# A third mixer whose attention takes two heads at a time, with its output norm inside the loop and the convolution's layer norm beside it

## The chip, the cores and the metric

The kernel runs on one core of a Trainium2 chip. It is one launch of about 63,000 instructions on five engines: TensorE (PE, matrix products into the PSUM), VectorE (DVE), ScalarE (ACT, activation functions), GpSimd (POOL) and SyncE (SP, which issues the weight transfers). The metric is the device time of one execution in microseconds, less is better.

## What is computed

Three blocks follow each other on 512 tokens of 1024 channels; the change touches the mixer of the third one only. Cut to that mixer, in the names of the reference:

```python
u = h @ w_in
q, k, v, iq, ik, iw, ca, cg = jnp.split(u, split_pts, axis=-1)     # 8 heads of 64
...                                  # norm of q and k per head, partial rotation
attn = dsa_sparse_attention(q, k, v, iq, ik, iw)
conv = conformer_conv(ca, cg, w_dw, b_dw, g_conv_ln, b_conv_ln)
mixed = jnp.concatenate([rms_norm(attn, g_out_attn), rms_norm(conv, g_out_conv)], axis=-1)
x = x + gt1 * (mixed @ w_out)
```

The sparse attention goes in blocks of 128 queries. For each query an index score, a weighted sum of relu(iq . ik) over 8 index heads, picks the 128 best of the admissible keys; the softmax runs over the picked keys. The convolution is a causal depthwise one of 31 taps over 512 channels, then a layer norm over the channels, then silu.

## The kernel before

Everything lies transposed in SBUF: a tile is 128 channels by 512 tokens, and `arena[:, n, :]` is such a tile. PSUM has two groups of four banks of 512 columns, `gp` and `aux`. Each engine runs its own written order of instructions (`three_pe`, `three_act`, `three_dve`, `three_pool`), and semaphores tie them together; there is no planner. So an instruction that waits holds up everything behind it on its engine. `v(...)`, `a(...)` and `g(...)` issue an instruction and wait until it has ended; `tell` raises semaphores after that.

The attention (L1985 to L2085, used by the second block too) runs over 32 units, four blocks of 128 queries (`qb`) by eight heads, with (qb + 1) x 128 keys. For a unit PE multiplies queries by keys (64 rows of the array, L1999), adds the mask by a product with a unit matrix (L2001), transposes the chances in blocks of 128 (L2024) and multiplies values by them (64 columns of the array, L2008). DVE takes the maximum (L2064), scales it (L2068), and after the exponential takes the reciprocal of the sum (L2075) and normalises (L2077). ACT computes the exponential with its sum (L2048) and copies the transposes out (L2041). Scores run two units ahead, values one behind. `beside(u)` places other work between the units: on PE products for two of the four convolution tiles (`quad_products`, L2698, column groups of 32), on DVE the index selection of the last block (a round is L2916 and L2918, then nine steps in `select`), on ACT the bias of the two convolution tiles (L2825). The other two convolution tiles are summed tap by tap on DVE and on ACT with POOL (L2587).

All 32 units write their outputs to the four banks of `aux`, one half of 64 rows per head. After the last unit ACT copies the four banks out (L2832), DVE squares them (L2984), PE sums squares over the channels by products with ones (L2721), ACT takes the root (L492, L493), and DVE multiplies by it and by the gain (L2996). Behind that on the same engines, in turn, come the layer norm of the convolution (mean L2739, centring L2989, squares, a second root, scale and shift L1972 and L1974), silu (L2841), and its own norm (squares L2842, sums L2721, root, L598). The output projection `out3` (L2727) multiplies eight tiles, four of the attention and four of the convolution, by the weights: the attention halves of three output tiles first, then the sums of the convolution's norm, a fourth attention half, then, after the convolution's norm, all the rest.

## Time and profile before

| | us |
|---|---|
| median of the three runs (3328.88 to 3331.4) | 3331.13 |
| the profiled execution | 3344.26 |
| its span in the profile | 3342.5 |
| PE busy in the span | 3185.3 (95%) |
| DVE busy | 1574.2 (47%) |
| ACT busy | 1110.0 (33%) |
| POOL busy | 1172.6 (35%) |

Times inside the trace count from the start of the span. The mixer of the third block lies from about 2590 to 2980 us, its attention from 2818 to 2907 and its output projection to 2980. PE's busy share counts an instruction that waits for nothing but is in the array's pipeline; in the attention it says little, since products on half of the array count in full. An fp32 product appears in the trace as two passes, so "x8" stands for four of them.

### The profile page before, as it was taken

Reading aid. Unit: us, or ns where it says so; the run is one execution under the profiler, and the core shown is the slowest. Engines: PE = TensorE matmul, PEld = TensorE weight load, DVE = VectorE, ACT = ScalarE, POOL = GpSimd, SP = SyncE. Lnnn points to the kernel's source line nnn. Section 1 sums busy time; section 2 is a strip of 40 time slices with the busy share of each in tenths; the row PEclk is TensorE's granted clock in tenths of the full one; section 3 lists DMA queues with packets and bytes.
Section 4 is the critical chain, followed back from the end, with each engine's and each line's share of the span. In section 5 each row is a group of like instructions: output and inputs, shape, how many; then the busy total and the mean of one; then the engine's idle time right before and its main releaser. Section 6 shows DMA issues by size and latency. Waiting matters only on the chain.

```text
span 3342.5 us, 62930 instructions
## 1 busy us (share of the span) xinstructions
PE 3185.3 (95%) x25706; PEld 2418.5 (72%) x25706; DVE 1574.2 (47%) x2344; ACT 1110.0 (33%) x1562; POOL 1172.6 (35%) x603
## 2 busy tenths in 40 slices
PE   7999999979899999999999998989999899999999
PEld 5757888848688886777767866458887774448887
DVE  6755553185155555677331421445152567635060
ACT  5413343212433333443234313232222333522121
POOL 3333444414143421444434422014443255014443
PEclk9999999979899999999999999999999889999999
DMA  3212333313000001555423322113332122023333
GB/s 131 82 44 79 98 94 101 107 50 95 26 3 3 3 3 64 177 183 181 141 81 108 95 70 69 45 58 100 95 96 87 57 64 71 1 63 100 95 95 101
DMA packets 74611, 268.62 MB, mean 80 GB/s; under 512 B 8719, under 2 KB 8730, under 8 KB 74240
## 3 DMA queue, kind: packets, MB, share of 16 engines
q1 hardware_dynamic: 73536, 262.53, 24.7%
q0 software_dynamic: 896, 3.52, 0.3%
q8 instruction: 134, 2.20, 0.3%
q14 instruction: 45, 0.37, 0.0%
HBM read 261.71 MB, written 2.10 MB: 79 GB/s over the span
## 4 chain that ended last, share of the span: by engine, by line
PE 75%; issue 10%; DVE 7%; POOL 4%; ACT 3%; DMA 0%; POOLq 0%; DVEq 0%; SPq 0%; ACTq 0%
PE gp L388 53%; POOL w_low L357 4%; PE gp L1227 4%; PE gp L2194 2%; PE gp L314 2%; PE gp L2727 2%; PE aux L1357 1%; PE aux L1227 1%; PE gp L1999 1%; PE gp L2679 1%; PE aux L2008 1%; DVE arena L1679 1%; DVE aux L2894 1%; PE aux L1222 1%; PE aux L2627 1%
## 5 line engine op out<-in xcount | busy, mean ns | idle before, releaser
L357 POOL TENSOR_TENSOR w_low<-ring,w_high 128x1024 fp32r<-128x1024 f32 x397 | 956.0, 2409 | 1817.1 <-ACT w_high L326 1817.1
L326 ACT ACTIVATE w_high<-ring 128x1024 fp32r<-128x1024 f32 x397 | 420.1, 1059 | 1338.7 <-PE gp L388 1283.8
L388 PE MATMUL gp<-ffn_h,w_high 128*128 128x512 f32 x2432 | 757.7, 393 | 12.7 <-DVE ffn_h L418 5.1
L388 PEld LDWEIGHTS gp<-ffn_h,w_high 128*128 128x128 f32 x2432 | 455.1, 189 | 123.3 <-POOL w_low L357 12.6
L388 PE MATMUL gp<-ffn_h,w_low 128*128 128x512 f32 x1216 | 474.9, 391 | 0.0
L388 PE MATMUL gp<-ffn_high,w_high 128*128 128x512 f32 x928 | 362.2, 390 | 3.0 <-POOL w_low L357 2.9
L388 PE MATMUL gp<-ffn_low,w_high 128*128 128x512 f32 x864 | 336.8, 390 | 0.0
L388 PE MATMUL gp<-ffn_high,w_low 128*128 128x512 f32 x864 | 336.7, 390 | 0.0
L388 PEld LDWEIGHTS gp<-ffn_h,w_low 128*128 128x128 f32 x1216 | 229.2, 189 | 48.3
L2116 DVE TENSOR_TENSOR arena<-arena 128x512 f32<-128x512 f32 x64 | 152.5, 2383 | 200.7 <-ACTq L163 200.7
L388 PE MATMUL gp<-in_h,w_high 128*128 128x512 f32 x768 | 242.0, 397 | 4.4 <-DVE in_h L416 4.2
L388 PEld LDWEIGHTS gp<-ffn_high,w_high 128*128 128x128 f32 x928 | 174.6, 188 | 40.5 <-POOL w_low L357 3.7
L388 PEld LDWEIGHTS gp<-ffn_high,w_low 128*128 128x128 f32 x864 | 162.6, 188 | 34.1
L388 PEld LDWEIGHTS gp<-ffn_low,w_high 128*128 128x128 f32 x864 | 162.6, 188 | 33.3
L388 PEld LDWEIGHTS gp<-in_h,w_high 128*128 128x128 f32 x768 | 146.0, 191 | 38.4 <-issue 7.3
L388 PE MATMUL gp<-in_h,w_low 128*128 128x512 f32 x384 | 151.1, 394 | 0.0
L388 PE MATMUL gp<-hyena_high,w_high 128*128 128x512 f32 x320 | 130.0, 406 | 16.1 <-POOL w_low L357 13.7
L388 PE MATMUL gp<-hyena_high,w_low 128*128 128x512 f32 x320 | 126.6, 396 | 0.0
L1083 ACT ACTIVATE arena<-gp,par 128x512 f32<-128x512 f32 x88 | 68.1, 773 | 119.9 <-DVEq L163 119.9
L2861 DVE SCALAR_TENSOR_TENSOR X<-gp,par,X 128x512 f32<-128x512 f32 x24 | 18.0, 751 | 184.4 <-PE gp L388 152.6
L388 PE MATMUL gp<-h_low,w_high 128*128 128x512 f32 x256 | 101.6, 397 | 0.0
L646 DVE TENSOR_TENSOR X<-gp,X 128x512 f32<-128x512 f32 x16 | 11.1, 691 | 192.0 <-PE gp L388 192.0
(475 smaller groups left out, 5068.9 us busy)
## 6 DMA issues: line engine op xcount, KB each, us to landing
ring<-in_weights SPq DMA_DIRECT2D x437, 512.0 KB, 3.5
H<-in_ada SPq DMA_DIRECT2D x48, 512.0 KB, 4.2
arena<-arena SPq DMA_DIRECT2D x32, 67.5 KB, 2.0
X<-in_x SPq DMA_DIRECT2D x4, 512.0 KB, 7.2
out_x<-X SPq DMA_DIRECT2D x8, 256.0 KB, 3.0
arena<-in_sm POOLq DMA_DIRECT2D x1, 1024.0 KB, 5.0
cst<-in_cst SPq DMA_DIRECT2D x1, 756.0 KB, 9.5
arena<-in_hy_f_w POOLq DMA_DIRECT2D x1, 512.0 KB, 5.2
```

What stands on the lines that cost most here:

```text
L314: last = nc.tensor.matmul(gp[0:width, t.bank, :], ring[:, slab % RING, i * P:i * P + width], rhs(k, t), start=(k == 0), stop=(k == sum(kt) ...
L326: nc.scalar.activation(w_high[:, slab % PARTS, :], ring[:, slab % RING, :], ACT.Copy).then_inc(high_ready, 1)
L357: nc.gpsimd.tensor_tensor(w_low[:, slab % PARTS, :], ring[:, slab % RING, :], w_high[:, slab % PARTS, :], ALU.subtract).then_inc(low_ready, 1)
L388: last = nc.tensor.matmul(gp[:, t.bank, :], wt[:, slab % PARTS, w], x(k), start=(k == 0 and q == 0), stop=(k == sum(kt) - 1 and q == 2))
L1083: nc.scalar.activation(tmp, z, ACT.Identity, scale=ff_cols(layer, t, 1), bias=pcol("ff_conv_b", layer * 2 * F1T + t.idx)).then_inc(aff_rea ...
L1222: last = nc.tensor.matmul(out[h], lhsT[h], rhs[h], start=start, stop=True, skip_group_check=True)
L1227: return nc.tensor.matmul(out[HEADS[cols]], lhsT[HEADS[rows]], rhs[HEADS[rows]], start=start, stop=True, skip_group_check=True)
L1357: last = nc.tensor.matmul(out, XS[d][rows, half4(h, j)], const("eye64")[rows, :], start=True, stop=True, skip_group_check=True)
L1679: return nc.vector.scalar_tensor_tensor(out=arena[:, (wMA, wMB)[m % 2] + i if m < 3 else (wLA, wLB)[m % 2] + i, :], in0=arena[:, wXX + i, ...
L2116: v(nc.vector.tensor_tensor(f, f, f, ALU.mult))
L2194: last = nc.tensor.matmul(gp[:, t.bank, :], ring[:, slab % RING, t.j * P:(t.j + 1) * P], arena[:, bOUT + 2 * b + k, :], start=(k == 0), st ...
L2727: last = nc.tensor.matmul(gp[:, t.bank, :], ring[:, (st.slab0 + t.j) % RING, i * P:(i + 1) * P], arena[:, dAT + i, :], start=(i == 0), sto ...
```

## The change

The attention of the third block gets its own functions (`pairs_pe`, `pairs_act`, `pairs_dve`) over 16 pairs of heads; the second block keeps the old ones. In a pair the two score products go to the two halves of the array's rows one after the other, into two banks, and the two value products alternate between the two halves of its columns. One maximum, one small product and one reciprocal serve both heads. With up to 256 keys both heads are transposed into one bank and copied at once; with more, the second head's transposes wait for the copy of the first.

The outputs of a block of queries go to `aux[:, qb % 2, :]`. They are copied out after each block (`kept`), squared, summed, rooted and normalised inside the loop, at the pairs that the lists in `beside` name; only the last block's norm is left behind the loop.

The convolution's tiles are folded on POOL into one tile, so that a sum over the channels is one product with ones (`channel_sum`) and not four. Mean, centring (POOL), squares (ACT), their folding (POOL), root (ACT) and scaling (POOL) go beside the pairs; gain and shift of the layer norm become the scale and bias of silu's activation. The squares behind silu are folded on DVE. The quad products move to `aux` bank 3 and to other pairs.

```diff
-        QUAD_UNITS = {-1: (0, 1), **{u: (u + 2,) for u in range(0, 6)}, **{u: (u + 1,) for u in range(7, 15)}}
+        QUAD_PAIRS = {-1: (0, 1), 0: (2, 3, 4), 1: (5, 6, 7), 3: (8, 9, 10), 4: (11, 12, 13), 5: (14, 15)}
...
@@ three_pool
-            g.tell(cv_ready)
+            g(nc.gpsimd.tensor_tensor(CV_FOLD, y, arena[:, dCV + 1, :], ALU.add))
+            for i in range(2):
+                pool.wait_ge(cv_freed, CV_FREED0 + i + 1)
+                g(nc.gpsimd.tensor_tensor(CV_FOLD, CV_FOLD, arena[:, dCV + 2 + i, :], ALU.add))
+            g.tell(cv_folded)
+            pool.wait_ge(cv_stat, USED + 1)
+            for k in range(4):
+                nc.gpsimd.tensor_tensor(arena[:, dCV + k, :], arena[:, dCV + k, :], CV_MEAN, ALU.add).then_inc(ln_c, 1)
+            pool.wait_ge(cv_sq, USED + 1)
+            for k in range(1, 4):
+                pool.wait_ge(cv_sq, USED + k + 1)
+                g(nc.gpsimd.tensor_tensor(CV_SQ(k), CV_SQ(k), CV_SQ(k - 1), ALU.add))
+            g.tell(cv_folded)
+            pool.wait_ge(cv_stat, USED + 2)
+            for k in range(4):
+                nc.gpsimd.tensor_tensor(arena[:, dCV + k, :], arena[:, dCV + k, :], CV_ROOT, ALU.mult).then_inc(cl_ready, 1)
...
@@ three_pe
+            def beside_pairs(i):
+                quad_products(QUAD_PAIRS.get(i, ()))
+                if i in (6, 10, 14):
+                    head_squares_sum(pe, i // 4 - 1)
+                if i == 7:
+                    channel_sum(0, CV_FOLD)
+                if i == 11:
+                    channel_sum(1, CV_SQ(3))
...
@@ pairs_pe
+            def score(i):
...
+                for h in range(2):
+                    nc.tensor.matmul(gp[:, 2 * (i % 2) + h, 0:nk], arena[half(h), dQ + hp, q_cols(qb)],
+                                     arena[half(h), dK + hp, 0:nk], start=True, stop=False, skip_group_check=True)
+                for h in range(2):
+                    last = nc.tensor.matmul(gp[:, 2 * (i % 2) + h, lo:nk], mask3[:, 0, EYE], chosen, start=False, stop=True,
+                                            skip_group_check=True)
...
+            for i in range(PAIRS):
+                if i + 2 < PAIRS:
+                    score(i + 2)
+                turn(i, 0)
+                if qb_of(i) < 2:
+                    turn(i, 1)
+                if i:
+                    values(i - 1)
+                if qb_of(i) >= 2:
+                    turn(i, 1)
+                beside(i)
+            values(PAIRS - 1)
...
@@ out3_pe
-            pe.wait_ge(cv_ready, 4)
-            pe.wait_ge(dsa_out, 1)
-            for k in range(4):
-                last = nc.tensor.matmul(aux[:, 0, :], ones, arena[:, dCV + k, :], start=(k == 0), stop=(k == 3))
...
-            sums(1, arena_tiles(42))
-            sums(2, arena_tiles(46))
-            pe.wait_ge(an_ready, 4)
+            head_squares_sum(pe, 3)
+            pe.wait_ge(an_ready, 4 * 4)
             for t in tiles[0:RING - 1]:
                 attention_half(t)
-            sums(3, arena_tiles(46))
+            channel_sum(2, CV_SQ(3))
             attention_half(tiles[RING - 1])
...
@@ three_act, beside
+                if i in (4, 8, 12):
+                    kept(i // 4 - 1)
+                if i == 8:
+                    act.wait_ge(cv_sum, USED + 1)
+                    nc.scalar.activation(CV_MEAN, aux[:, 3, :], ACT.Copy, scale=-1.0 / 512).then_inc(cv_stat, 1)
+                if i in (9, 10):
+                    for k in (2 * i - 18, 2 * i - 17):
+                        act.wait_ge(ln_c, 2 + k)
+                        square(k, cv_sq)
+                if i in (7, 11, 15):
+                    head_norm_root(i // 4 - 1)
+                if i == 13:
+                    channel_root(1)
+
+            nc.scalar.preload_act_table_set("natural_log_exp_and_others")
+            pairs_act(act, beside)
+            kept(3)
+            head_norm_root(3)
             for k in range(4):
                 act.wait_ge(cl_ready, k + 1)
-                a(nc.scalar.activation(arena[:, dCV + k, :], arena[:, dCV + k, :], ACT.Silu))
...
+                a(nc.scalar.activation(arena[:, dCV + k, :], arena[:, dCV + k, :], ACT.Silu, scale=pcol("g_conv_ln3", k),
+                                       bias=pcol("b_conv_ln3", k)))
+                square(k, cv_silu)
+            nc.scalar.preload_act_table_set("natural_log_exp_and_others")
+            channel_root(2)
...
@@ three_dve
+            def beside(i):
+                if i < 5:
+                    rounds(3, 5 + 2 * i, 7 + 2 * i)
+                elif i < 8:
+                    select(3, range(3 * i - 15, 3 * i - 12))
+                if i in (5, 9, 13):
+                    head_squares(i // 4 - 1)
+                if i in (8, 12):
+                    head_norms(i // 4 - 2)
+
+            pairs_dve(dve, v, beside)
+            head_norms(2)
+            head_squares(3)
+            head_norms(3)
```

## Rows read from the trace of the kernel before

**Rows 1.** Chain of waits, attention's start; columns: start us, length us, what.

```profile
2820.19 1.28 ACT L2048
```

**Rows 2.** Chain of waits, from the last values to the projection.

```profile
2906.70 0.61 ACT arena L2832
...
2920.58 10.57 PE gp L2727 x24
2931.15 3.45 PE aux L2721 x8
2934.62 0.70 ACT root L492
...
2938.80 41.48 PE gp L2727 x96
```

**Rows 3.** Instructions in order of time, DVE, a unit of 128 keys.

```profile
2832.19 0.16 DVE L2075 RECIPROCAL root<-root 128x1 f32<-128x1 f32 x1
2832.39 0.29 DVE L2077 TENSOR_SCALAR arena<-arena,root 128x128 f32<-128x128 f32 x1
...
2832.74 0.29 DVE L2064 TENSOR_REDUCE root<-gp 128x1 f32<-128x128 f32 x1
...
2833.19 0.08 DVE L2916 MATCH_VALUE_LOAD arena<-arena 128x8 f32 x1
...
2834.70 0.16 DVE L2075 RECIPROCAL root<-root 128x1 f32<-128x1 f32 x1
```

**Rows 4.** Instructions in order of time, PE, a unit of 512 keys.

```profile
2896.45 1.12 PE L1999 MATMUL gp<-arena 64*128 64x512 f32 x2
...
2897.51 0.50 PE L2001 MATMUL gp<-sel,mask 128*128 128x512 f32 x1
...
2897.84 0.60 PE L2024 MATMUL gp<-cst,arena 128*128 128x128 f32 x4
...
2898.37 1.09 PE L2008 MATMUL aux<-arena 128*64 128x128 f32 x8
...
2899.39 1.12 PE L1999 MATMUL gp<-arena 64*128 64x512 f32 x2
```

**Rows 5.** PE in order of time: three index heads; chain: a quad step.

```profile
2672.20 1.13 PE L2627 MATMUL aux<-arena 64*128 64x256 f32 x6 [3.71 <-DVEq L163]
...
2831.06 0.99 PE gp L2698 x8
```

**Rows 6.** Groups by form, DVE, 2815 to 2907; columns as in the page's part 5.

```profile
L2064 DVE TENSOR_REDUCE root<-gp 128x1 f32<-128x512 f32 x8 | 5.5, 692 | 10.3 <-PE gp L2001 10.3
L2064 DVE TENSOR_REDUCE root<-gp 128x1 f32<-128x256 f32 x8 | 3.4, 422 | 3.9 <-PE gp L2001 3.9
```

**Rows 7.** Groups by form, ACT, 2815 to 2907.

```profile
L2048 ACT ACTIVATE arena<-gp,root,arena 128x512 f32<-128x512 f32 x8 | 6.2, 778 | 0.3 <-DVE root L2068 0.3
L2048 ACT ACTIVATE arena<-gp,root,arena 128x384 f32<-128x384 f32 x8 | 5.4, 671 | 0.9 <-DVE root L2068 0.5 <-ACT arena L2825 0.3
L2041 ACT ACTIVATE arena<-gp 128x384 f32<-128x384 f32 x8 | 3.9, 490 | 7.5 <-PE gp L2024 7.4
```

**Rows 8.** Instructions in order of time: POOL additions, and DVE and POOL at 2754.

```profile
2818.41 6.95 POOL L2587 TENSOR_TENSOR arena<-arena 128x512 f32<-128x512 f32 x5 [1.35 <-ACT arena L2809]
...
2754.13 2.42 DVE L2931 TENSOR_SCALAR arena<-arena 128x384 f32<-128x384 f32 x1
...
2753.96 2.38 POOL L357 TENSOR_TENSOR w_low<-ring,w_high 128x1024 fp32r<-128x1024 f32 x1 [1.07 <-ACT w_high L326]
```

**Rows 9.** Busy time by stretch; columns: stretch, length, five engines, granted clock, DMA.

```profile
2838.00:2842.00 4.00, 2.74 (x12) 1.13 (x16) 3.79 (x12) 2.36 (x7) 0.00 (x0) 0.87 0.00 0
2842.00:2844.00 2.00, 2.00 (x10) 0.50 (x2) 0.97 (x3) 0.00 (x0) 0.00 (x0) 0.50 0.01 4
2606.00:2626.00 20.00, 20.00 (x69) 17.40 (x68) 0.39 (x2) 2.19 (x5) 2.37 (x1) 0.50 0.07 27
2068.00:2084.00 16.00, 10.15 (x24) 3.18 (x24) 9.76 (x15) 4.86 (x8) 0.00 (x0) 1.00 0.00 0
```

More of the change, by code:

```diff
@@ L2687, in three_pe, with channel_sum @@
                 pe.wait_ge(drained[b], (STAGE["out3"].tile0 - b + BANKS - 1) // BANKS)
+            def channel_sum(n, src):
+                pe.wait_ge(cv_folded, USED + n + 1)
+                nc.tensor.matmul(aux[:, 3, :], ones, src, start=True, stop=True).then_inc(cv_sum, 1)
             def quad_products(steps):
@@ L2714, in out3_pe, with head_squares_sum @@
+        def head_squares_sum(pe, qb):
+            pe.wait_ge(dsa_sq, USED + qb + 1)
+            for hp in range(4):
+                last = nc.tensor.matmul(aux[:, qb % 2, 0:P], ones, AT_SQ(qb)[:, hp * P:(hp + 1) * P], start=(hp == 0),
+                                        stop=(hp == 3))
+            last.then_inc(dsa_sum, 1)
+        def out3_pe(pe, channel_sum):
             st = STAGE["out3"]
             tiles = list(loop_tiles(pe, st))
-            def sums(bank, src):
-                for k in range(4):
-                    n_pe.sq += 1
-                    pe.wait_ge(sq_ready, n_pe.sq)
-                    last = nc.tensor.matmul(aux[:, bank, :], ones, src(k), start=(k == 0), stop=(k == 3))
-                last.then_inc(sum_ready, 1)
-                n_pe.sums += 1
@@ L2848, in three_act, with pairs_act, exp, copy @@
                 split_stage_act(act, a, f"ff2{'ab'[i]}_3")
+        def pairs_act(act, beside):
+            def exp(i):
+                act.wait_ge(at_max, PAIR0 + i + 1)
+                if i >= 2:
+                    act.wait_ge(at_tr, PAIR0 + 2 * i - 2)
+                for h in range(2):
+                    nc.scalar.activation(arena[:, chances(i) + h, 0:nk_of(i)], gp[:, 2 * (i % 2) + h, 0:nk_of(i)], ACT.Exp,
+                                         bias=pair_stat(i, 1)[:, h:h + 1], scale=head_root(i, 1, h),
+                                         accum_out=pair_stat(i, 2)[:, h:h + 1]).then_inc(at_exp, 1)
+            def copy(i):
+                nk = nk_of(i)
+                if i >= 2:
+                    act.wait_ge(at_pv, PAIR0 + i - 1)
+                if qb_of(i) < 2:
+                    act.wait_ge(at_tr, PAIR0 + 2 * i + 2)
+                    nc.scalar.activation(arena[:, turned(i):turned(i) + 2, 0:nk],
+                                         aux[:, 2, 0:2 * nk].rearrange("p (h n) -> p h n", h=2), ACT.Copy).then_inc(at_pt, 2)
+                else:
+                    for h in range(2):
+                        act.wait_ge(at_tr, PAIR0 + 2 * i + h + 1)
+                        nc.scalar.activation(arena[:, turned(i) + h, 0:nk], aux[:, 2, 0:nk], ACT.Copy).then_inc(at_pt, 1)
+            exp(0)
+            for i in range(PAIRS):
+                if i + 1 < PAIRS:
+                    exp(i + 1)
+                copy(i)
+                beside(i)
@@ new lines, in pairs_dve, with maximum @@
+        def pairs_dve(dve, v, beside):
+            def maximum(i):
+                dve.wait_ge(at_score, PAIR0 + i + 1)
+                v(nc.vector.tensor_reduce(pair_stat(i, 0), gp[:, score_banks(i), 0:nk_of(i)], AX.X, ALU.max))
+                nc.vector.scalar_tensor_tensor(out=pair_stat(i, 1), in0=pair_stat(i, 0), scalar=-1.0, in1=head_root(i),
+                                               op0=ALU.mult, op1=ALU.mult).then_inc(at_max, 1)
+            maximum(0)
+            maximum(1)
+            for i in range(PAIRS):
+                dve.wait_ge(at_exp, PAIR0 + 2 * i + 2)
+                v(nc.vector.reciprocal(pair_stat(i, 3), pair_stat(i, 2)))
+                for h in range(2):
+                    p = arena[:, chances(i) + h, 0:nk_of(i)]
+                    nc.vector.tensor_scalar(p, p, pair_stat(i, 3)[:, h:h + 1], None, ALU.mult).then_inc(at_norm, 1)
+                if i + 2 < PAIRS:
+                    maximum(i + 2)
+                beside(i)
@@ L2951, in three_dve @@
             convolve(range(30, CONVK + 1))
-            v.tell(cv_ready, cv_own)
+            v.tell(cv_own)
             rotate(4)
@@ new lines, in head_norms, with beside @@
+            def head_norms(qb):
+                dve.wait_ge(dsa_root, USED + qb + 1)
+                for k in range(4):
+                    o = arena[:, dAT + k, q_cols(qb)]
+                    nc.vector.scalar_tensor_tensor(out=o, in0=o, scalar=pcol("g_out_attn3", k), in1=ROOT_AT[:, q_cols(qb)],
+                                                   op0=ALU.mult, op1=ALU.mult).then_inc(an_ready, 1)
+            def beside(i):
+                if i < 5:
[6 more added lines that the diff above has]
+                    head_norms(i // 4 - 2)
```

151 lines of the change are left out of this document (88 added, 63 removed).

## The prediction

> **What bounds the kernel now.** I read the page first for the whole, then the chain of waits from the last pass of the convolution taps to the end of the output projection, then the instructions in order of time inside the attention, then the groups by form. Two stretches matter.
>
> The attention of 32 units (one head, 128 queries each) starts its first exponential when the table load ends at 2821.47 [rows 1] and its last products are copied out at 2906.70 [rows 2]. In the first 16 units VectorE (DVE) sets the pace: from one reciprocal to the next it runs without a pause, 2834.70 - 2832.19 = 2.51 us a unit: reciprocal 0.20, normalising 0.35, the maximum with its small product 0.45 (0.29 of it the maximum), and one round of the index selection, 1.51 [rows 3]. In the last units TensorE (PE) sets it: a score of 512 keys, its mask, four transposes and the value products start at 2896.45, 2897.51, 2897.84 and 2898.37, and the next score at 2899.39, 2.94 us with no wait for anyone [rows 4].
>
> Then the tail. From 2906.70 PE waits, with sums between, until the normalised heads let the projection start at 2920.58, 13.9 us later [rows 2]. Four more sums of squares take 3.45 us of PE, and the projection goes on at 2938.80, 4.2 us after those sums end [rows 2].
>
> **The change, part by part.** Pair i is two heads; pairs 0 to 3 have 128 keys, 4 to 7 256, 8 to 11 384, 12 to 15 512.
>
> *The two halves of the array.* Six pass records of index products with 64 rows, heads alternating between the halves, take 1.13 us for 256 columns [rows 5]. One after the other they need more: 24 full passes of 512 columns take 10.57 [rows 2], 0.44 each, 0.22 at 256 columns, 1.32 for six. Side by side four slots are needed, 0.88 plus some 0.2 of start. Eight passes on quarter-width column groups take 0.99 us at 512 columns where in series they would take 3.5 [rows 5]. So I count a pair of scores, and a pair of value products, as one head's.
>
> PE per pair at 512 keys: score 1.06 as now, two masks 0.33 + 0.21, two turns of 0.53, values 1.02 [rows 4], in all 3.7 us; scaled by columns 2.9 at 384 and 2.1 at 256. Two heads now take 5.9, 4.7 and 3.6.
>
> *Pairs 0 to 7: DVE.* A pair saves against two units one reciprocal (0.20), and it takes one maximum of 256 elements, 0.422 [rows 6] plus the same 0.16 behind it, instead of two with their products, 0.90 [rows 3]. That is 5.02 - 0.20 - 0.32 = 4.5 us for a pair with its two rounds. The 16 steps of quad products, three a pair at 0.99 [rows 5], make PE 4.2 us there, under DVE. Pairs 2 to 4 take the maximum of 512 elements ahead, 0.692 instead of 0.422 [rows 6], and pair 4 normalises 256 keys: 4.7, 4.7 and 4.85. Pairs 5 to 7 have no rounds but nine selection steps, which I take at the 0.692 of a 512-wide pass but for the tiny one, 5.7 together, 0.7 of head squares, and some 2.0 each of softmax work: 3.95, 4.35, 4.1. Sum 4.45 + 4.45 + 4.7 + 4.7 + 4.85 + 12.4 = 35.6. The first pair's two exponentials end at 2822.4, since the table is loaded at the same point. Pair 8 is reached at 2858.0.
>
> *Pairs 8 to 15: ScalarE (ACT).* Here all of the queue counts: it runs the next pair's exponentials, copy 0, waits for the second turn (one bank for both), copy 1, and then what is now put beside it. At 384 keys two exponentials are 2 x 0.671 plus a read of the accumulator, about 1.5, the copies 0.49 each [rows 7], and the wait for the second turn about 0.6 (a turn's latency is 0.60 at 512 [rows 4]): 3.1. At 512 keys 1.75 + 0.60 + 0.72 + 0.60 = 3.7. Added beside it: copies of the outputs at pairs 8 and 12 (0.6 each, as the copy at 2906.70 [rows 2]), the channel mean 0.6, four squares of about 0.65, one root of 512 columns, two passes of 0.70, 1.4 (the first stands at 2934.62 [rows 2]) and one root of 128, about 0.8; 6.8 together. PE needs 2.9 and 3.7 a pair, so ACT is late next. ACT enters pair 8 at 2857.0. Seven pairs of exponentials 11.5, eight times copy, wait, copy 14.1, the additions 6.8, and 1.4 for two waits on PE (first turn of pair 8, and of pair 15) give 2890.8; the last values take 1.05 plus their semaphores: 2892.4, against 2906.7 now. **The loop gives 14.3.**
>
> If PE alone set these pairs, it would need 4 x 2.9 + 4 x 3.7 + 2.9 of moved sums = 29.3 instead of 34.5.
>
> *GpSimd (POOL).* Fourteen additions and products of 128x512, about 1.39 us each [rows 8], come into the loop: three folds, four centrings, three sums of squares, four scalings. ACT waits for the centrings before its squares: they would end at 2867.7, the first two at 2865.0, just ahead of ACT at 2865.4. The last scaling ends at 2890.2, and its silu comes at 2897. ACT's wait for them stands ahead of the next exponentials, so a late one moves every pair behind it.
>
> What DVE and POOL do to each other: a DVE operation on 384 elements of the normalising's kind (128 take it 0.29 [rows 3]) started at 2754.13 and took 2.42 us, ending 0.2 us after the POOL subtraction that ran from 2753.96 for 2.38 [rows 8]. The Trainium skill (SBUF — State Buffer, "Who interferes with whom") states the rule: the port pair that DVE and GpSimd share is an exclusive lock, so whichever starts second is blocked fully. By that rule every one of the fourteen operations could hold up one DVE operation for its whole length, and the loop would lose 14 x 1.39 = 19; the trace agrees that a whole operation's blocking occurs. By where the operations fall, only the first three lie in the stretch that DVE bounds, and in the ACT stretch a normalisation has over 1.5 us before its turn is wanted. So the price lies between 0 and 4.2; I take 1.
>
> *The tail.* Now only the last 128 queries are left: one copy 0.6, squares 0.7, four sums of 128 columns (0.86 + 0.2), a root of 128 columns (0.8), four products of 128 columns. Those take 0.69 each at 512 (4.18 less the root's 1.4, by four [rows 2]) and a 128-wide pass takes 0.29 [rows 3]; I take 0.31. With DVE's norm of the third block queued just ahead (1.2, ending 0.4 after the copy), the projection starts 4.8 us after the last values, where it takes 13.9. **Gain 9.1.** If the four products cost 0.69 each, 1.5 less.
>
> *The last sums.* Three DVE additions turn 3.45 us of sums into one of 0.86: **gain 2.6.** Silu with its table load and the squares (1.3 + 5.3 on ACT from 2896) and the additions end at 2903.4; PE comes to the sum at about 2907.7 after three half tiles of 10.57/3 each. So they are covered by 4 us. Without that cover they would cost up to 5. The 4.2 us from sum to norms stays, with the fourth half tile over it.
>
> *At no cost:* the removed centring and scale-and-shift of DVE lay under the tail counted above; SP's loads aren't moved.
>
> *The clock.* From 2842 to 2844 the granted clock is 0.50 (1.2 GHz), after a stretch in which PE was busy 2.74 of 4 us [rows 9]; this cost about 1.5 us, which the new order gets rid of, and may pay again. After pair 2, which has no quad products, PE is idle for some 3 us, and in the tail twice for 2. Between no fall and two falls of 2 us each, I take 1.
>
> **Sum:** 14.3 + 9.1 + 2.6 - 1 - 1 = 24, from 3344.3 (the profiled execution) to 3320. The median of the runs shown is 13 us lower; the gain carries over: 3331.1 - 24 = 3307.
>
> **Rivals.**
> *PE halves the clock for long.* From 2606 to 2626 it stays at 0.50 with PE busy all 20 us [rows 9], on full passes with short ones between. One such stretch in pairs 0 to 5 doubles 4.2 us of PE against DVE's 4.6, so each pair takes 8.4 and 20 us lose about 9: 3316. **The slower side** is this, kept through the whole loop: PE needs 29 us for the first eight pairs and 29 for the rest, at half clock 116 instead of 70, so 46 are lost against 24: 3353. It decides at 24 us of loss, some 37 us at 1.2 GHz. Against it: the same products in less time leave PE denser than in the present loop, which holds 2.4 GHz but for 3 us, and from 2068 to 2084 with PE busy 10.15 of 16 us the clock is 1.00 [rows 9].
> *The halves run one after the other.* Then score and values double: PE at 512 keys 3.7 + 1.7 = 5.4 against ACT's 4.3, 4.8 lost in four pairs, some 3 in pairs 4, 5 and 8 to 11: 3315. Against it stand rows 5.
> *ACT isn't the bound:* if its additions fit into its waits, PE's 29.3 holds: 3302.
> *POOL becomes the bound:* the centrings blocked by DVE as in rows 8 make ACT wait up to 1.4 each at pairs 9 and 10, and the folds up to 4.2: 3313.
>
> **How the numbers follow.** Forecast 0.60, 3307; POOL 0.10; a long stretch of the low clock 0.12, through the whole loop 0.03; halves in series 0.04; PE alone 0.08; nothing gained, because ACT or DVE waits in a circle that I don't see, 0.03. Range 3299 to 3318: PE alone and its small terms below, POOL, series and one clock stretch above. A measurement of this kernel tells about 0.2%, 6.7 us. Faster by more than that holds for all but the last two and a tail: 0.93; within 0.03; slower 0.04.
>
> **What would show it.** Right: last values near 2892, the projection 5 us later, DVE without idle time in pairs 0 to 4, ACT without in 8 to 13, one sum pass pair before the fourth half tile. Wrong: DVE or ACT idle there, waiting for POOL or PE; score records of a pair longer than one head's; a granted clock of 0.50 beyond 4 us; silu's sum late for the projection.

## The result, and the profile after

The changed kernel takes 3320.17 us in the median of its runs (3303.27 to 3324.91), the kernel before 3331.13 beside it; the ratio is 0.9951, with an interval of 0.9936 to 0.9965. By the ratio that is 16 us less (12 to 21): 0.9951 x 3331.13 = 3314.8, inside the range of 3299 to 3318 and 7.8 above the forecast of 3307. The two medians alone differ by 11 us, and 3320.17 itself would lie 2 above the range. Faster was right; 24 us was too much.

Executions of one kernel differ by up to some 25 us, and stages that the change doesn't touch are found at different granted clocks of TensorE (below). So the steps are read from the **stretch** from ScalarE's table load ahead of the attention to the 96 passes of the projection, 118.61 us before (2820.19 to 2938.80 in [rows 1, 2]). The chain of waits of the kernel after (columns: start us, length us, what):

```profile
2800.58 1.28 ACT L2946
...
2874.75 0.61 ACT arena L2906
...
2875.38 0.70 DVE arena L3140
...
2876.13 1.17 PE aux L2807 x8
...
2877.32 0.38 ACT arena L2910
...
2877.72 0.32 ACT arena L2911
...
2878.07 1.15 DVE arena L3146 x4
...
2879.26 13.46 PE gp L2818 x24
2892.72 0.87 PE aux L2714 x2
...
2897.79 41.48 PE gp L2818 x96
```

The stretch is 2897.79 - 2800.58 = 97.21 us, 21.4 shorter. Against the rows of before it divides as follows:

| part | before | after | gain | forecast |
|---|---|---|---|---|
| table load to the last copy of outputs | 86.51 | 74.17 | 12.34 | 14.3 |
| last copy to the projection | 13.88 | 4.51 | 9.37 | 9.1 |
| three half tiles | 10.57 | 13.46 | -2.89 | part of -1 (clock) |
| from there to the 96 passes | 7.65 | 5.07 | 2.58 | 2.6 |

Inside the loop, DVE's reciprocals of pairs 0, 8 and 15 start at 2802.90, 2842.39 and 2868.68: 39.49 us for pairs 0 to 7 (forecast 35.6) and, from pair 8 to the last copy, 32.36 (forecast 34.4).

**The clock.** Busy time by stretch of the kernel after (stretch, length, PE, weight loads, DVE, ACT, POOL, granted clock, DMA share, GB/s):

```profile
2812.00:2816.00 4.00, 3.24 (x26) 1.59 (x18) 3.41 (x10) 1.90 (x5) 0.92 (x1) 1.00 0.02 4
2816.00:2820.00 4.00, 2.00 (x10) 0.87 (x14) 3.83 (x11) 1.45 (x6) 0.34 (x1) 0.61 0.00 0
2820.00:2824.00 4.00, 4.00 (x24) 0.80 (x16) 2.56 (x7) 0.29 (x2) 0.00 (x0) 0.54 0.00 0
...
2876.00:2880.00 4.00, 1.90 (x9) 1.47 (x10) 1.21 (x5) 2.62 (x4) 0.00 (x0) 0.79 0.00 0
2880.00:2884.00 4.00, 4.00 (x6) 1.66 (x5) 1.04 (x2) 3.90 (x7) 0.00 (x0) 0.50 0.00 0
2884.00:2888.00 4.00, 4.00 (x9) 1.66 (x9) 1.04 (x2) 2.17 (x3) 0.00 (x0) 0.86 0.00 0
```

And PE in order of time (start, length, what, idle time before and what ended it):

```profile
2818.00 0.69 PE L2772 MATMUL aux<-cst,arena 128*128 128x128 f32 x2 [2.76 <-DVE arena L3007]
...
2819.25 4.96 PE L2725 MATMUL aux<-arena 128*32 128x512 f32 x24
...
2826.01 2.78 PE L2725 MATMUL aux<-arena 128*32 128x512 f32 x24
```

Pair 2 has no quad products; PE idles 2.76 us there, the clock falls to 1.2 GHz, and the three quads of the next pair take 4.96 us instead of 2.78. DVE, which sets the pace, waits for the scores behind them: pair 4 comes 7.25 us ahead of pair 5 (2821.89 to 2829.14) where 4.85 were forecast. The same happens in the tail, at the half tiles.

**GpSimd and VectorE.** In order of time, DVE at pairs 0, 1, 2 and 6, then POOL:

```profile
2803.10 1.49 DVE L3007 TENSOR_SCALAR arena<-arena,root 128x128 f32<-128x128 f32 x2
...
2808.27 0.79 DVE L3007 TENSOR_SCALAR arena<-arena,root 128x128 f32<-128x128 f32 x2
...
2817.66 0.48 DVE L3007 TENSOR_SCALAR arena<-arena,root 128x128 f32<-128x128 f32 x2
...
2835.91 1.22 DVE L3095 TENSOR_TENSOR_SCAN arena<-arena 128x512 f32<-128x512 f32 x1
2837.17 1.32 DVE L3097 TENSOR_SCALAR arena<-arena 128x512 f32<-128x512 f32 x1
```

```profile
2798.80 5.51 POOL L2595 TENSOR_TENSOR arena<-arena 128x512 f32<-128x512 f32 x4 [1.35 <-ACT arena L2892]
...
2807.51 1.26 POOL L2597 TENSOR_TENSOR arena<-arena 128x512 f32<-128x512 f32 x1
...
2836.21 2.00 POOL L2600 TENSOR_TENSOR arena<-arena 128x512 f32<-128x512 f32 x1 [19.87 <-ACTq L163]
```

The normalisations of pairs 0 and 1 and the last selection operation of pair 6 ran while POOL's additions did: 1.01, 0.31 and 0.83 us longer than their undisturbed likes (0.48 at pair 2; 0.49 for the same selection operation in the run spread, below). The additions at pair 0 (L2595) are those of the convolution's taps, which the kernel before runs at this place too (L2587 in [rows 8]); only L2597 and L2600 are folds that the change brings.

### The profile page after: what moved, and what is told of

It reads as the page before. It is cut to its first block, busy times and chain, and to the rows that moved or that the text cites. A ratio compares the mean times of both kernels' runs of the same rounds, so it can differ in the third digit from the quotient of the medians.

```text
span 3301.4 us, 62854 instructions
## 1 busy us (share of the span) xinstructions
PE 3137.2 (95%) x25712; PEld 2394.2 (73%) x25712; DVE 1574.7 (48%) x2299; ACT 1105.8 (33%) x1559; POOL 1192.8 (36%) x617
## 4 chain that ended last, share of the span: by engine, by line
PE 75%; issue 10%; DVE 7%; POOL 4%; ACT 3%; DMA 0%; POOLq 0%; DVEq 0%; ACTq 0%; SPq 0%
PE gp L388 54%; POOL w_low L357 4%; PE gp L1227 4%; PE gp L2194 2%; PE gp L314 2%; PE gp L2818 2%; PE aux L1357 1%; PE aux L1227 1%; PE gp L2702 1%; DVE arena L1679 1%; DVE aux L3056 1%; PE aux L1222 1%; PE aux L2650 1%; ACT arena L667 0%; PE aux L746 0%
```

## The experiments

Each row is one profiled execution; "0 to 8" and "8 to 15" are the times between DVE's reciprocals of those pairs, "tail" goes from the last copy of outputs to the projection, "tiles" is the three half tiles, "ratio" the timed one to the kernel before.

| kernel | attention starts | 0 to 8 | 8 to 15 | tail | tiles | stretch | ratio and interval |
|---|---|---|---|---|---|---|---|
| before | 2820.2 | | | 13.88 | 10.57 | 118.61 | 1 |
| before_again | 2813.2 | | | 13.88 | 12.26 | 121.58 | 0.9995 (0.9979 to 1.001) |
| after | 2800.6 | 39.49 | 26.29 | 4.51 | 13.46 | 97.21 | 0.9951 (0.9936 to 0.9965) |
| after_again | 2818.3 | 40.40 | 26.28 | 4.51 | 13.56 | 98.21 | 0.9945 (0.9923 to 0.9966) |
| series | 2815.2 | 42.89 | 32.85 | 4.51 | 13.64 | 108.32 | 0.9981 (0.9968 to 0.9993) |
| norms_late | 2806.8 | 39.48 | 27.44 | 7.93 | 12.22 | 101.95 | 0.9963 (0.995 to 0.9975) |
| conv_late | 2817.7 | 40.41 | 23.39 | 12.77 | 12.41 | 102.44 | 0.9973 (0.996 to 0.9987) |
| light_act | 2805.5 | 39.50 | 26.31 | 4.52 | 13.47 | 97.26 | 0.9954 (0.9935 to 0.9973) |
| no_pool | 2818.3 | 40.31 | 26.28 | 4.51 | 13.55 | 98.12 | 0.9928 (0.9907 to 0.9949) |
| warm2 | 2799.8 | 36.89 | 26.27 | 4.51 | 10.57 | 91.70 | 0.9943 (0.9925 to 0.9961) |
| warmtail | 2816.7 | 40.38 | 26.28 | 4.51 | 10.57 | 95.20 | 0.9942 (0.992 to 0.9965) |
| warmboth | 2822.0 | 37.58 | 26.29 | 4.51 | 10.57 | 92.42 | 0.993 (0.9911 to 0.9949) |
| spread | 2815.6 | 37.52 | 26.28 | 4.51 | 13.29 | 95.06 | 0.9937 (0.9915 to 0.9958) |
| spread_tail | 2819.8 | 37.53 | 26.28 | 4.51 | 10.57 | 92.34 | 0.9942 (0.9929 to 0.9956) |

**Both kernels once more: how much is the change's own?** No edit.

> The changed kernel once more, nothing edited. Its first profile is 41 us shorter than that of the kernel before, though the timed runs give about 16: 19.6 us of the 41 lie ahead of the first exponential, in code that the change doesn't touch. Theory A (the time granted at 1.2 GHz differs from run to run in the untouched stages, and the first profile was a lucky one there): from the table load ahead of the attention (start) to the start of the 96 passes of the projection the stretch again takes 97 us, give or take 2, against 118.6 before, and the total comes to about 3320 because the stages ahead of it are 10 to 17 us longer than in the first profile. Theory B (the clock falls for longer inside the changed stretch in most runs, and the first profile was a lucky one there): the stretch takes 103 to 110 us, with 15 to 25 us at a granted clock of 0.50 in it.

> The kernel before once more, for a second profile. The stretch is read from the start of ScalarE's table load ahead of the attention to the start of the 96 matmul passes of the projection: 118.6 us in the first profile of the kernel before, 97.2 and 98.2 in the two of the changed one. Theory A (the change is worth some 20 us in its own stretch; the timed ratio shows less because the stages ahead, whose code is the same, are granted less of the high clock in most executions of the changed kernel): this stretch comes out at 111 to 119, and the table load stands 5 to 15 us ahead of the 2820.2 of the first profile. Rival B (the first profile of the kernel before had an unusually long stretch, and the change is worth the timed 12 to 18 us there): the stretch is 110 to 113 with the table load near 2820 again.

The chains of before_again, then of after_again:

```profile
2813.22 1.28 ACT L2048
...
2914.89 12.26 PE gp L2727 x24
...
2934.80 41.48 PE gp L2727 x96
```

```profile
2818.28 1.28 ACT L2946
...
2897.85 13.56 PE gp L2818 x24
...
2916.49 41.48 PE gp L2818 x96
```

The stretch repeats within 1 us after and within 3 before (121.58, above what either theory had): its gain is 20 to 24 us by these four profiles. The start of the attention moves by up to 18 us between executions of one kernel. One part of that, in code that the diff doesn't touch, lies between two table loads of ACT, in the kernel after and in after_again:

```profile
2616.92 1.28 ACT L2867 ACT_TABLE_LOAD   x1
...
2734.85 1.28 ACT L2879 ACT_TABLE_LOAD   x1 [0.17 <-ACT arena L2867]
```

```profile
2628.57 1.28 ACT L2867 ACT_TABLE_LOAD   x1
...
2752.56 1.28 ACT L2879 ACT_TABLE_LOAD   x1 [0.17 <-ACT arena L2867]
```

117.93 and 123.99 us for the same work, with the granted clock at 0.99 from 2618 to 2734 in the first and 0.93 from 2630 to 2752 in the second. The two profiles of before have the long one there (124.1 us, 0.93 in the first of them), as have eight of the twelve of the changed kernel and its variants. So that the changed kernel meets the low clock more often upstream, which was theory A's reason for the smaller timed gain, isn't borne out.

What is shown is a gain of 20 to 24 us in the stretch of these four profiles, and a timed one of 16 (12 to 21) and, in the repeat, 18 (11 to 26). The two may differ by nothing but scatter. It also matters that both profiles of before are long executions of their kernel: 3344.26 and 3340.26, 13 and 5 us above the medians beside them, while after's is 17 below its median and after_again's 2 above. Whether the stretch is shorter in an execution of before near the median, no profile here shows; the difference of some 5 us stays open.

**Are the halves of the array used at once?**

```diff
-                for h in range(2):
-                    nc.tensor.matmul(gp[:, 2 * (i % 2) + h, 0:nk], ...)
-                for h in range(2):
+                for h in range(2):
+                    nc.tensor.matmul(gp[:, 2 * (i % 2) + h, 0:nk], ...)
                     last = nc.tensor.matmul(gp[:, 2 * (i % 2) + h, lo:nk], mask3[:, 0, EYE], chosen, ...)
...
-                for b in range(qb + 1):
-                    for h in range(2):
+                for h in range(2):
+                    for b in range(qb + 1):
                         last = nc.tensor.matmul(head_out(i, h), ...)
```

> The two halves of the array in turn: for each pair the mask of the first head stands between the two scores, and all value products of the first head stand ahead of the second's. Nothing else is changed, results are the same. If the halves run side by side in the changed kernel, PE needs 0.21 us more for score and values each per 128 keys of a pair: at 512 keys 1.7 us a pair on top of some 3.7. Where ACT or DVE sets the pace (pairs 0 to 3, 8 to 11) most of it is covered, so the loop gets 5 to 9 us longer. If they never ran side by side: no difference, within 1 us.

PE in order of time, a pair of 512 keys in the kernel after and in series:

```profile
2861.27 1.13 PE L2758 MATMUL gp<-arena 64*128 64x512 f32 x4
2862.33 0.73 PE L2761 MATMUL gp<-sel,mask 128*128 128x512 f32 x2
2862.90 0.60 PE L2772 MATMUL aux<-cst,arena 128*128 128x128 f32 x4
2863.43 1.09 PE L2783 MATMUL aux<-arena 128*64 128x128 f32 x16
```

```profile
2884.29 1.12 PE L2758 MATMUL gp<-arena 64*128 64x512 f32 x2
2885.34 0.50 PE L2760 MATMUL gp<-sel,mask 128*128 128x512 f32 x1
2885.77 1.12 PE L2758 MATMUL gp<-arena 64*128 64x512 f32 x2
2886.83 0.50 PE L2760 MATMUL gp<-sel,mask 128*128 128x512 f32 x1
2887.17 0.60 PE L2771 MATMUL aux<-cst,arena 128*128 128x128 f32 x4
2887.70 1.58 PE L2782 MATMUL aux<-arena 128*64 128x128 f32 x16
```

Two heads' scores take the time of one (1.13 against 1.12 for one), and their value products 1.09 against 1.58 in turn. In series the stretch is 108.32, 10 to 11 longer than after, where 5 to 9 were expected for the loop, and the kernel 10 to 12 us slower by the ratios: about half of the stretch's gain and more than half of the timed one hang on this order. A small part of it, some 0.2 us a pair of 512 keys, is the masks, which series takes apart as well (1.25 us more for scores and masks together, 1.05 of it the scores). The Trainium skill states the bound (TensorEngine Tiling (Array Packing), section "Theoretical Speedup"): up to 2 times where a dimension is at most 64. The scores reach it here; the value products, whose two heads share their rows and differ in their columns, take 1.09 for two heads as for one alone [rows 4], and against the two in turn gain 1.58 / 1.09 = 1.45.

**What sets pairs 8 to 15?** Three kernels. conv_late moves the convolution's norm behind the loop:

```diff
-                if i == 7:
-                    channel_sum(0, CV_FOLD)
-                if i == 11:
-                    channel_sum(1, CV_SQ(3))
...
+            channel_sum(0, CV_FOLD)
             head_squares_sum(pe, 3)
+            channel_sum(1, CV_SQ(3))
             pe.wait_ge(an_ready, 4 * 4)
...
             kept(3)
+            act.wait_ge(cv_sum, USED + 1)
+            nc.scalar.activation(CV_MEAN, aux[:, 3, :], ACT.Copy, scale=-1.0 / 512).then_inc(cv_stat, 1)
+            for k in range(4):
+                act.wait_ge(ln_c, 2 + k)
+                square(k, cv_sq)
             head_norm_root(3)
+            channel_root(1)
```

> Alone the convolution's layer norm is moved back: its mean, the four squares, their sum and its root run behind the last pair instead of beside pairs 8 to 13. Theory A (ScalarE paces pairs 8 to 15 without reserve, as the prediction's sum has it): the loop gets shorter by some 3 to 4 us (mean 0.7, four squares of some 0.6, the logarithm and exponential of 1.2), and the chain mean, centring on GpSimd, squares, adds on GpSimd, sum, root, scaling on GpSimd, silu ends after the first halves of the projection: 15 to 25 us from the last copy of outputs until the convolution's first silu, so that the last sums come late by 8 to 15 us and the kernel is 5 to 12 us slower than the changed one. Rival B (ScalarE had reserve in the loop): the loop stays at some 74 us, and the kernel is 10 to 15 us slower.

light_act leaves ACT's part out, and GpSimd works on other data, so that the convolution's half of the result is another:

```diff
-                    nc.scalar.activation(CV_MEAN, aux[:, 3, :], ACT.Copy, scale=-1.0 / 512).then_inc(cv_stat, 1)
+                    act.sem_inc(cv_stat, 1)
...
-                        square(k, cv_sq)
+                        act.sem_inc(cv_sq, 1)
...
-                    channel_root(1)
+                    act.wait_ge(cv_sum, USED + 2)
+                    act.sem_inc(cv_stat, 1)
```

> ScalarE's part of the convolution's norm in the loop is left out: the mean's copy, the four squares, and the logarithm and exponential of its root (some 4.3 us of ScalarE's busy time beside pairs 8 to 13); GpSimd does its adds and products as before on other data, so that the convolution's half of the result is another. Theory A (from pair 8 on ScalarE sets the pace): the stretch from the table load to the last copy of outputs, 74.2 us in the changed kernel, gets shorter by 3 to 4.5 us, with nothing lost behind it. Rival B (TensorE sets the pace there, and ScalarE's work lay in its waits): it gets shorter by under 1.5 us.

no_pool leaves POOL's part out, and the convolution's half is again another:

```diff
-                nc.gpsimd.tensor_tensor(arena[:, dCV + k, :], arena[:, dCV + k, :], CV_MEAN, ALU.add).then_inc(ln_c, 1)
+                pool.sem_inc(ln_c, 1)
...
-                g(nc.gpsimd.tensor_tensor(CV_SQ(k), CV_SQ(k), CV_SQ(k - 1), ALU.add))
...
-                nc.gpsimd.tensor_tensor(arena[:, dCV + k, :], arena[:, dCV + k, :], CV_ROOT, ALU.mult).then_inc(cl_ready, 1)
+                pool.sem_inc(cl_ready, 1)
```

> GpSimd's operations of the convolution's norm are left out (the four centrings, the three adds of squares, the four scalings; its signals stay, so that the convolution's half of the result is another); ScalarE's mean, squares and root stay. In the trace of the changed kernel VectorE's scalings of pairs 10, 11 and 15 took 2.59, 1.80 and 2.51 us for two instead of 0.75 and 0.88 while GpSimd's were running. Leaving out ScalarE's part alone gave nothing in the loop: VectorE's reciprocal of pair 8 to that of pair 15 took 26.31 us against 26.29, and GpSimd's operations then blocked other scalings (2.15, 2.57, 1.58, 1.90 and 2.31 us); leaving out both, by moving the whole norm behind the loop, took 23.39. Theory A (from pair 8 on the lock between GpSimd and VectorE takes what ScalarE would give): without GpSimd's operations the two reciprocals stand 23.5 to 25 us apart. Theory B (ScalarE paces, the blocked scalings lie in its time): 26 to 26.5 us. Theory C (the prediction's 1 us for the lock in the whole loop): 25.5 to 26.

From pair 8 to 15 it is 26.29 us after, 26.31 without ACT's part, 26.28 without POOL's, and 23.39 without either (conv_late). Each alone gives nothing. But conv_late takes two products with ones out of the loop too, and one of them lies on the chain of the kernel after, among 13 us of PE:

```profile
2852.11 0.52 PE aux L2772 x3
...
2856.86 0.86 PE aux L2714 x2
...
2865.28 0.60 ACT arena L2984
```

The same 13 to 14 us of PE, with its 0.86, stand in the chains of light_act (2857.00 to 2871.46) and no_pool (2870.67 to 2883.82). So up to 0.86 of conv_late's 2.9 may be PE's; a kernel without ACT's and POOL's parts but with that product wasn't run. Why leaving out ACT's alone gives nothing is seen in light_act, POOL and then DVE:

```profile
2849.94 5.27 POOL L2604 TENSOR_TENSOR arena<-arena 128x512 f32<-128x512 f32 x4 [6.78 <-ACTq L2936]
```

```profile
2849.25 2.15 DVE L3147 SCALAR_TENSOR_TENSOR arena<-arena,par 128x128 f32<-128x128 f32 x4
2851.32 0.15 DVE L3005 RECIPROCAL root<-root 128x2 f32<-128x2 f32 x1
2851.51 2.57 DVE L3008 TENSOR_SCALAR arena<-arena,root 128x384 f32<-128x384 f32 x2
```

POOL's centrings start earlier against the pairs and block the norms (2.15 instead of 1.13) and the normalisations (2.57 instead of 0.75). In the kernel after such blockings happen too (2.59 at pair 10, 1.80 at pair 11, 2.51 at pair 15), but in time that ACT and PE take in any case: without them nothing is gained. So theory A of light_act fell, and no_pool went as its theory B says. (Its ratio of 0.9928 with an unchanged stretch shows how far the timed ratios scatter.) With both gone, from pair 8 to the last copy it takes 29.46 us (2860.43 to 2889.89), near the 29.3 that the prediction gave for PE alone; how far that is luck is open, as its 2.9 of moved sums were counted with the product that conv_late takes out.

Behind the loop conv_late pays more than was thought. PE in order of time:

```profile
2900.58 2.08 PE L2714 MATMUL aux<-arena,cst 128*128 128x512 f32 x2 [8.15 <-POOLq L163]
```

The sum stands ahead of the projection in PE's queue and waits 8.15 us for POOL, so even the attention halves are late: a tail of 12.77. The stretch is 4.2 longer than that of after_again, and by the ratios the kernel is 7 to 9 us slower than the changed one.

**The norm per 128 queries.** norms_late moves the squares, sums, roots and normalisations of the first three blocks behind the loop, with root and normalisation over all 512 queries at once.

```diff
-                if i in (6, 10, 14):
-                    head_squares_sum(pe, i // 4 - 1)
...
+            pe.wait_ge(dsa_out, 3)
+            for qb in range(4):
+                head_squares_sum(pe, qb)
...
-                root_of(ROOT_AT[:, q_cols(qb)], aux[:, qb % 2, 0:P]).then_inc(dsa_root, 1)
+                root_of(ROOT_AT, aux[:, 0, :]).then_inc(dsa_root, 1)
```

> Alone the norm of the attention's outputs is moved back: the squares, their sums, roots and the normalizing of the first three blocks of queries run behind the last pair instead of in the loop, each over all 512 queries where that is possible (4 squares of 512 columns, 16 matmul passes of 128 columns, one logarithm and one exponential of 512 columns, 4 normalizing operations). The prediction gave this move half a step of the tail: 4.51 us from the last copy of outputs to the projection in the changed kernel. Theory A: those 4.51 become some 7.5 to 9 (three more squares of 0.6, twelve more passes of 0.06, two functions of 512 columns instead of 128 for some 0.6 more, and longer norms for some 0.8 more), while ScalarE's and VectorE's turns in the loop become lighter by some 1 to 2.5 us: net 1 to 4 us slower than the changed kernel. Rival B (the loop is paced by ScalarE, so that what leaves it gives back as much as the tail costs): within 1 us.

The tail grows from 4.51 to 7.93, as theory A has it. The loop, lighter as it is, doesn't give the 1 to 2.5 us that were expected of it: pairs 8 to 15 take 27.44 instead of 26.29. The granted clock falls at their start and end (0.69 from 2848 to 2852, 0.72 from 2876 to 2880), where it is 1.00 in the kernel after; whether that is the whole cause wasn't tried. The stretch is 3.7 to 4.7 longer; the timed ratios (0.9963 against 0.9951 and 0.9945) go the same way, with intervals that overlap.

**The clock's price.** warm2 adds dummy products behind pair 2, warmtail three in the tail's waits, warmboth both:

```diff
                 quad_products(QUAD_PAIRS.get(i, ()))
+                if i == 2:
+                    for m in range(3):
+                        for g in range(4):
+                            nc.tensor.matmul(aux[g * GROUP:(g + 1) * GROUP, 1, :], quad(0, m, g), ...)
```

```diff
+            nc.tensor.matmul(aux[:, 2, :], ones, X[:, 0, :], start=True, stop=True)
             head_squares_sum(pe, 3)
+            for _ in range(2):
+                nc.tensor.matmul(aux[:, 2, :], ones, X[:, 0, :], start=True, stop=True)
             pe.wait_ge(an_ready, 4 * 4)
```

> Three steps of products of no use (12 products on quarter columns into a free bank, some 2.7 us of PE) are added behind pair 2, where PE stood idle for 2.76 us and the granted clock fell right after. Theory A (that gap is why the clock falls): no fall at pairs 2 and 3, the 24 quad passes of pair 3 take 2.8 us and not 4.96, the maximum of pair 6 doesn't wait 2.6 us, and the loop is 2.5 us shorter: total 2 to 4 us below the unedited kernel. Theory B (the clock falls for what the products are, not for the gap): the fall stays or moves by a pair, total unchanged or up to 1 us longer.

> Three products of no use (128x512, 0.86 us each) are put into the two gaps of PE between the last values and the first half tile of the projection, one ahead of the last block's sum and two behind it. Theory A (those gaps of 1.4 and 2.0 us make the clock fall as the projection starts): no fall, 24 passes of the half tiles take 10.6 us and not 13.46, total 2 to 3 us below the unedited kernel. Theory B: the fall stays, total unchanged or 0.5 us longer, as PE comes late to the sum.

> The two fillers together: twelve passes of the tap products once more behind pair 2, and three products of the ones behind the last values and around the last sums, so that TensorE has no long idle stretch in the loop or in the tail. The filler behind pair 2 alone gave a stretch of 91.70 us from the table load to the projection's 96 passes, with the granted clock at 1.00 all through the loop and the tail; the filler in the tail alone 95.20 with the fall behind pair 2 left. Theory A (the loss of clock is 2.6 at pairs 2 and 3 plus 2.9 in the half tiles, each in its own place): both together give 91 to 93, as the first alone did by not falling in the tail either, and a time 3 to 7 us below the changed kernel's. Rival B (the fall is put off, not avoided): a fall shows elsewhere in the stretch, which stays at 95 to 98.

Busy time by stretch of warm2, whose attention starts at nearly the same time as that of the kernel after:

```profile
2816.00:2820.00 4.00, 3.95 (x36) 1.74 (x36) 3.83 (x11) 1.52 (x5) 0.00 (x0) 1.00 0.00 0
2820.00:2824.00 4.00, 4.00 (x38) 1.64 (x33) 3.81 (x10) 1.51 (x5) 0.00 (x0) 1.00 0.00 0
...
2872.00:2876.00 4.00, 1.35 (x9) 1.16 (x10) 1.76 (x5) 2.07 (x4) 0.00 (x0) 1.00 0.00 0
2876.00:2880.00 4.00, 4.00 (x10) 1.81 (x10) 0.69 (x1) 3.90 (x6) 0.00 (x0) 1.00 0.00 0
```

No fall, 2.60 us less from pair 0 to 8, and 10.57 for the half tiles, although the tail's waits are as they were. So those waits alone don't decide the fall there. The fillers in the tail alone give 10.57 there and leave the loop at 40.38. Together they give 92.42, nearly what the first alone does: against the kernel with the same start (warm2 with after, warmboth with after_again) the losses are 2.6 to 2.8 in the loop and 2.9 to 3.0 in the half tiles, and they are the clock's.

One more fall shows in some of the profiles. In after_again the granted clock is 0.75 and 0.82 from 2820 to 2828 already, and pair 1 takes 5.44 us instead of 4.46; the same shows wherever pairs 0 to 7 take 40.3 us or more with the halves at once, and in warmboth, whose filler comes behind it (5.41). The kernel after, warm2, norms_late and light_act don't lose this 0.9 us.

**A version that has work where PE idled.** spread deals out the same quads, two to a pair; spread_tail has the tail's fillers too:

```diff
-        QUAD_PAIRS = {-1: (0, 1), 0: (2, 3, 4), 1: (5, 6, 7), 3: (8, 9, 10), 4: (11, 12, 13), 5: (14, 15)}
+        QUAD_PAIRS = {-1: (0, 1), 0: (2, 3), 1: (4, 5), 2: (6, 7), 3: (8, 9), 4: (10, 11), 5: (12, 13), 6: (14, 15)}
```

> The same products as in the changed kernel, but its sixteen quads of taps are dealt out two to a pair over pairs 0 to 6, in place of three behind each of pairs 0, 1, 3 and 4 and none behind pair 2, so that TensorE has work where it idled 2.76 us ahead of the fall of its clock. Theory A (it is the idle stretch behind pair 2 that lets the clock fall): the granted clock stays at 1.00 in pairs 2 to 5, VectorE's reciprocal of pair 8 comes 36 to 37.5 us after that of pair 0 (39.5 in the changed kernel, 36.9 with the filler), and the stretch is 91.5 to 95. Rival B (a waiting ScalarE copy of the first folded channels behind pair 2 delays the next exponential, or the thinner quads leave TensorE idle elsewhere): 38.5 to 41, and the stretch is 96 to 99.

> Two quads of taps to a pair over pairs 0 to 6 and the three filling products of the ones in the tail, together: the version of the runs so far that should serve best, as its loop holds only products that are wanted. Dealing out the quads alone gave 37.52 us from VectorE's reciprocal of pair 0 to that of pair 8 and 95.06 for the stretch, with the clock still falling in the tail (24 passes of the first half tiles in 13.29); the fillers in the tail alone gave 10.57 for those passes. Theory A (each filling acts in its own place): 37 to 38, then 10.6, and a stretch of 91.5 to 93. Rival B (the fall in the tail comes again although TensorE is filled, as the loop behind it differs): 13 and 94.5 to 95.5. The timed ratio should be 0.990 to 0.995 by A; runs of such kernels scatter by some 15 us, so a difference of 5 us to the changed kernel may not show in it.

Dealing out gives 2 to 3 us in the loop without an added product (37.52 and a stretch of 95.06, both just above theory A's bounds; the granted clock is 1.00 in pairs 2 to 5, but still 0.66 from 2820 to 2824, ahead of pair 2), and with the tail's fillers the stretch is 92.34, 5 to 6 below the changed kernel's. In the timed ratio it doesn't show: 0.9942 (0.9929 to 0.9956), against 0.9951 and 0.9945. Medians of 3315 to 3317 us for warm2, warmboth, spread and spread_tail, against 3320 of the changed kernel, point the same way, with intervals that overlap: better than before is shown, better than the change isn't.

## Why the prediction was right, and where it was off

In the stretch 24 us were forecast and 21.4 came. That is near because misses of opposite sign met: pairs 0 to 7 lost 3.9 and the half tiles 2.9, while pairs 8 to 15 gave 2.0, the tail and the start 0.2, and 2 had been set aside for the clock and the lock. The 2.0 of pairs 8 to 15 were luck, as the reason given for those pairs was right in part only.

- **Pairs 0 to 7, forecast 35.6, measured 39.49.** The DVE walk was sound: pairs 1 and 3 take 4.46 and 4.43 us (forecast 4.45 and 4.7). The 3.9 lost are the clock and the lock above all. The clock behind pair 2 took 2.4 (7.25 against 4.85). POOL's lock made pair 0 0.72 longer than forecast (5.17 against 4.45) and took 0.83 of the 1.18 that pair 6 was too long. One selection step there, taken at the 0.692 of a 512-wide pass, is a scan of 1.22, but others take 0.43 to 0.48 and give most of that back. The other pairs are off by at most 0.3 each, and their sum by -0.4.
- **Pairs 8 to 15, forecast 34.4, measured 32.36.** The mechanism was right in part only. ACT is not without idle time; it waits 0.70 to 0.95 a pair for the second turn (the transposes of the pair's second head), where 0.6 and 0.72 were assumed, and between pairs 10 and 13 the chain is PE's for 13 us (2852.11 to 2865.28). "ACT sets the pace" should have read: ACT and PE in a circle, with POOL's lock close behind. ACT's pieces were counted too long: two exponentials at 512 keys 1.51 from start to copy (2862.35 to 2863.86), not 1.75; two squares 1.04, not 1.30. What was put beside the pairs took 5.4, not 6.8 (the items listed for it come to 6.6).
- **Tail, forecast 9.1, measured 9.37; last sums 2.6 and 2.58.** Nearly step by step as written: the four products of 128 columns take 1.15 (1.24 were taken), the third block's norm ends with the copy (2875.33) and not 0.4 behind it, the channel sum's input stands ready when the half tiles end, and 4.20 us lie between it and the rest.
- **The clock, taken at 1: the step that failed most.** The place was named, pair 2 and the two waits of the tail, but the price of a fall was taken from the 2 us at low clock before, and by the granted clocks above each fall here lasts 6.8 us (0.39 + 0.46 and 0.21 + 0.50 + 0.14 of full clock missing in stretches of 4 us, twice that for half clock, an estimate): 2.4 + 2.9 = 5.3 in the first profile, and by the fillers 5.5 to 5.8. Two of the prediction's own signs of being wrong came with it: DVE idle in pairs 0 to 4 (2.61 us at pair 4, waiting for PE's scores) and the low clock beyond 4 us.
- **The lock, taken at 1 for fourteen operations.** Where DVE sets the pace the folds took 0.31 + 0.83 = 1.1, as taken; elsewhere the fourteen took nothing, 26.29 against 26.28. Left out of the sum were the taps' additions at pair 0, another 1.01; in the kernel before, the same additions held up the first two normalisations by 0.05 and 0.15 only (0.34 and 0.44 instead of 0.29). The rule that the prediction takes from the Trainium skill (SBUF — State Buffer, "Who interferes with whom") is borne out by the blocked operations above; its sum for all fourteen operations, 19, is not, since most of them fall where another chain takes the time in any case.
- **Rivals.** Halves in series: excluded by the rows, and its price was 10 to 11 us, not 8 (pairs 0 to 7 lost 2.5 to 3.4 of them, where only pairs 4 and 5 were counted). The long low clock: 6.8 us at a time, not 20. POOL as the bound: no, 26.28 against 26.29 without it.
- **Carried to the median.** The gain was worked out on an execution of 3344.3, 13 us above the median, and carried over whole. In the stretch it is 21.4; timed it is 16 (12 to 21). Whether those 5 us are scatter, or a stretch of before that is shorter in most executions than in the two profiled, isn't settled.

## What to carry to other kernels

When an engine's work is dealt out to the turns of a loop, deal it so that TensorE has some in every turn: three, three, none cost 2 to 3 us that two, two, two didn't. Before taking load from one engine of a circle, ask who stands right behind: here ACT's 4 us or POOL's eleven operations gave nothing alone, and 2.9 when both left with a product of TensorE. And judge a change of 0.5% by the stretch that it touches in several profiles as well as by the total, since stages with the same code can move by as much.

## What was not expected of the hardware

- TensorE's clock fell to 1.2 GHz behind a single idle stretch of 2.76 us in an otherwise dense loop (busy 3.24 of the 4 us before); with the tail's waits it fell in eight profiles without a filler in the tail (in the kernel after busy 1.90 of 4 us, 13.46 for the half tiles) and not in a ninth with PE busy 1.35 of 4 (warm2, 10.57).
- The same stage, with the same code, takes 117.9 or 124.0 us, and hardly anything between: four profiles of the twelve of the changed kernel and its variants have the first, eight the second, and so have both of before.
- POOL's addition of 128x512 takes 1.26 us undisturbed and 2.00 where DVE's operations cross it (2836.21), so the lock holds up both sides.
